# The gated delta rule of a two-block network: keys times state are subtracted from the values, and the inverse is applied once

## The chip, the core and the metric

The kernel runs on one core of one Trainium2 chip. The metric is the device time of one execution in microseconds (us), as the median of several runs. All arithmetic is float32. The engines are named as the profile names them: PE is the tensor engine (matrix products; PEld its weight loads), DVE the vector engine, ACT the scalar engine, POOL the GpSimd engine, SP the engine that issues most transfers.

## What is computed

The program is a whole network on 256 tokens of width 1024. A first block (dilated attention, a gated linear recurrence, two convolutional feed-forward layers) is followed by a second one: a mixer whose heads are half a gated delta rule and half a retention, and a gated feed-forward layer. The change touches only the delta rule, which has four heads of width 128 and runs over 512 positions (256 of context, 256 of the sequence), once forward and once backward:

```python
def gated_delta_rule(q, k, v, g, beta):
    ...
    kb = kc * bc[..., None]
    A = jnp.where(strict, jnp.einsum('nbhid,nbhjd->nbhij', kb, kc) * decay, 0.0)
    rhs = jnp.concatenate([vc * bc[..., None], kb * jnp.exp(G)[..., None]], axis=-1)
    sol = lax.linalg.triangular_solve(A + jnp.eye(CHUNK, dtype=A.dtype), rhs,
                                      left_side=True, lower=True, unit_diagonal=True)
    u, w = sol[..., :dv], sol[..., dv:]
    ...
    def step(S, xs):
        u_c, w_c, q_c, qk_c, k_c, gl = xs
        v_new = u_c - jnp.einsum('bhck,bhkv->bhcv', w_c, S)
        o = jnp.einsum('bhck,bhkv->bhcv', q_c, S) + jnp.einsum('bhij,bhjv->bhiv', qk_c, v_new)
        S = gl * S + jnp.einsum('bhck,bhcv->bhkv', k_c, v_new)
        return S, o
```

In words: with A the strictly triangular matrix of decayed key products, T the inverse of (I + A), beta the write strengths and exp(G) the decay since the start of the chunk, the new values of a chunk are T·(beta·V) − T·(beta·exp(G)·K)·S, where S is the 128x128 state. The same number is T·(beta·V − beta·exp(G)·(K·S)).

## The kernel before

The delta rule is worked in four steps of 128 positions (`STEPS`), each for two directions d (0 forward, 1 backward) and four heads. `TILE_OF[d][step]` says which tile of 128 positions a step takes; steps 0 and 1 are the context, steps 2 and 3 the sequence, and only these two give outputs. One `heads(bank, left, right)` is four 128x128x128 products into one bank of the accumulator memory `ps`; each float32 product shows as two records in the profile, so a call is x8 there, while a row of the instruction order counts it as x4.

For each step and direction the inverse T is built by doubling: inverses of 32x32 blocks come from an earlier stage and are spread into `X` by `expand` on DVE (L1968); `turn_inverse` on PE (L2492) transposes X into a bank, ACT copies it to `XTs` (`inverse_begin`, L1437); then two levels (`level_left`, `level_right`, L2502 and L2511) fill in the off-diagonal blocks of 32 and of 64. Between their products ACT copies (L1446, L1450), and DVE writes negated blocks back (`inverse_off`, L2033, after level 0, and `inverse_last`, L2039, after level 1).

With T at hand, the step before the change has three products. `key_rows` (DVE, L2068) makes the rows beta·exp(G)·K in `Rk`; `state_key_products` (PE, L2526) multiplies them with the inverse; ACT copies the result, negated, to `wT` (`state_keys`, L1453). `value_rows` (DVE, L2063) makes beta·V in `Rv`. `new_value_products` (PE, L2536) adds T·Rv and wT·St in the same bank, 4d+1. ACT copies that to `vnew` (`new_values`, L1458). Then `state_products` (L2565) and DVE's `new_state` (L2045, the update at L1963) carry the state `St` on; `between_tiles` and `within_tiles` (L2552, L2556) are the two parts of the outputs, which DVE's `outputs` (L2058, lines L1946 to L1951) adds up.

Every engine works through an order that is written out by hand. On PE it is the loop at L2587: while step s builds its inverse, the chain of step s − 1 (new values, state) runs between the levels. On DVE it is the loop at L2081. The order of one turn on PE is

```python
turn_inverse(step)
new_value_products(chain)
...
level_left(step, 0)
state_products(chain, 0)
level_right(step, 0)
state_products(chain, 1)
...
level_left(step, 1)
level_right(step, 1)
state_key_products(step)
```

where `chain` is step − 1, and the dots hold `between_tiles`, `late_scores` (L2570: the decay and score products of a later step) and `within_tiles`. After the loop come the new values of step 3, its outputs, the transposes of the retention output (`y_transposes`, L2476, which wait for `mixed`, signalled by DVE's `retention_norm`, L2017, and for the outputs of step 2), and then the output projection `p_mix2`, whose matrix products are at L620 and whose inputs DVE splits at L375 and L344. St lies, before the change, in a part of the keys' buffer `kT` that is no longer needed.

Of the kernel before, what the change touches and what calls it, by code (L numbers as in the profile page):

```python
# [9 lines left out]
ALU = mybir.AluOpType  # L10
# [3 lines left out]
P = 128  # L14
# [101 lines left out]
def build_program(nc, A, out):  # L116
    ctx = ExitStack()
    with ctx:
# [604 lines left out]
        def gain_ready(i):  # L723
# [78 lines left out]
        St = [kT[:, :, P * d:P * (d + 1)] for d in range(2)]  # L802
# [4 lines left out]
        X, XT0, XT1, Rk, Rv, wT, vnew = ([region(o + 512 * d, H4, P) for d in range(2)]  # L807
                                         for o in (23040, 24064, 25088, 10240, 13312, 14336, 32160))
# [280 lines left out]
        def _(act):  # L1089
# [363 lines left out]
            def state_keys(step):  # L1453
                for d in DIRS:
                    act.wait_ge(S_("wT"), nth(step - 1, d))
                    nc_a.activation(wT[d], B4(between_bank(step, d)), ACT.Copy, scale=-1.0).then_inc(S_("wT_out"), 1)

# [23 lines left out]
            state_keys(1)  # L1481
# [6 lines left out]
            state_keys(2)  # L1488
# [5 lines left out]
            state_keys(3)  # L1494
# [46 lines left out]
        def _(dve):  # L1541
# [526 lines left out]
            def key_rows(step, d):  # L2068

                t = TILE_OF[d][step]  # L2070
                factor = small[:, 176 + 4 * d:180 + 4 * d]
                v.tensor_tensor(factor, beta[:, t, 4 * d:4 * d + 4], EX[:, C_GE if d else C_LE, t, 4 * d:4 * d + 4], ALU.mult).then_inc(S_("beg"), 1)
                dve.wait_ge(S_("beg"), nth(step - 1, d))
                v.tensor_tensor(Rk[d], kn[:, t, :, :], bc(factor), ALU.mult).then_inc(S_("Rk"), 1)
# [6 lines left out]
            for step in range(1, STEPS):  # L2081
                for d in DIRS:
                    expand(step, d)
                for d in DIRS:
                    if step > 1:
                        dve.wait_ge(S_("wT"), nth(step - 2, d))
                    key_rows(step, d)
# [13 lines left out]
                if step == 3:  # L2101
                    retention_norm(0)
                inverse_last(step)
            outputs(2)
# [51 lines left out]
        def _(pe):  # L2156
# [369 lines left out]
            def state_key_products(step):  # L2526

                for d in DIRS:
                    inverse_ready(step, d)
                if step < STEPS - 1:  # L2530
                    pe.wait_ge(S_("decay"), 2 * TT2 + 2 + later(step + 1, 1))
                for d in DIRS:
                    pe.wait_ge(S_("Rk"), nth(step - 1, d))
                    heads(between_bank(step, d), Rk[d], XTs[step % 2][d]).then_inc(S_("wT"), 1)

            def new_value_products(step):  # L2536

                for d in DIRS:
                    pe.wait_ge(S_("Rv"), nth(step, d))
                    if step == 0:  # L2540
                        inverse_ready(0, d)
                        pe.wait_ge(S_("o_out"), 4)
                        heads(4 * d + 1, XTs[0][d], Rv[d]).then_inc(S_("vnew"), 1)
                    else:
                        pe.wait_ge(S_("wT_out"), nth(step - 1, d))
                        pe.wait_ge(S_("state"), nth(step - 1, d))
                        for h in range(H4):
                            mm(ps[:, 4 * d + 1, h * P:(h + 1) * P], XTs[step % 2][d][:, h, :], Rv[d][:, h, :], True, False)
                            last = mm(ps[:, 4 * d + 1, h * P:(h + 1) * P], wT[d][:, h, :], St[d][:, h, :], False, True)
                        last.then_inc(S_("vnew"), 1)  # L2550
# [19 lines left out]
            def late_scores(step):  # L2570

                for d in DIRS:
# [3 lines left out]
                    else:  # L2576
                        pe.wait_ge(S_("wT_out"), nth(0, d))
# [9 lines left out]
            for step in range(1, STEPS):  # L2587
# [17 lines left out]
                level_left(step, 1)  # L2605
                level_right(step, 1)
                state_key_products(step)
            new_value_products(3)
            between_tiles(3)
# [145 lines left out]
```

## Time and profile before

| | |
|---|---|
| median of 3 runs | 1347.32 us (1344.45 to 1348.63) |
| the profiled execution, its own time | 1342.24 us |
| its span, first to last instruction | 1339.8 us |
| PE busy | 1263.2 us (94% of the span) |
| DVE busy | 911.9 us (68%) |
| ACT busy | 698.9 us (52%) |
| the delta rule's four steps | about 1036 to 1107 us of the span |
| PE, granted clock, mean | 0.981 of full speed |

A line of the trace in order of time gives the start in us from the span's start, the time in us, the engine, the line, the operation, what is written and read, its shape, and the number of records merged in it; in brackets, where there is one, the idle time of the engine ahead of it and what ended that. The line L208 is a helper through which most plain products go, so these are told apart by shape and by place: 128x128 is a `heads` call, 128x32 a level 0, 128x64 a level 1.

### The profile page before, as it was taken

What the parts mean: (1) busy time and instruction counts of PE and PEld (TensorE: products, weight loads), DVE (VectorE), ACT (ScalarE), POOL (GpSimd) and SP (SyncE); (2) the same over time, 40 slices, a digit from 0 to 9 for tenths busy, and PEclk for the clock granted to TensorE, in tenths of its full rate; (3) what the DMA queues carried; (4) which work ended last, traced back from release to release, by engine and by line L of the source; (5) the groups of instructions that cost most, each with busy time, mean ns of one, the idle gap of its engine ahead of it and who ended that gap; (6) DMA issues with size and microseconds to landing.
All of it is one profiled execution on the core that took longest, in us unless ns stands there. A gap on an engine that the chain in (4) does not pass through costs nothing.

```text
span 1339.8 us, 19324 instructions
## 1 busy us (share of the span) xinstructions
PE 1263.2 (94%) x7808; PEld 1083.2 (81%) x7808; DVE 911.9 (68%) x1411; ACT 698.9 (52%) x1138; POOL 75.8 (6%) x126
## 2 busy tenths in 40 slices
PE   7999999989999999989999999999996798899997
PEld 6999989768888887977888877786875786788885
DVE  4464553447888757576888876755898676766665
ACT  5444544446666645666666755334441444455553
POOL 1000000010000001001000001021011201000000
PEclk9999999999999999989999999999997899899999
DMA  9753334656555557337555557112542005555551
GB/s 366 295 189 126 126 133 182 211 180 254 188 188 187 184 195 267 126 126 299 188 189 188 189 189 266 70 63 81 187 168 57 2 2 203 201 192 191 192 199 49
DMA packets 31718, 230.74 MB, mean 172 GB/s; under 512 B 11000, under 2 KB 14704, under 8 KB 18704
## 3 DMA queue, kind: packets, MB, share of 16 engines
q1 hardware_dynamic: 25568, 218.14, 45.2%
q10 hardware_dynamic: 5056, 7.73, 1.6%
q0 software_dynamic: 1008, 3.67, 0.7%
q8 instruction: 61, 1.00, 0.3%
q14 instruction: 25, 0.20, 0.0%
HBM read 225.82 MB, written 3.71 MB: 171 GB/s over the span
## 4 chain that ended last, share of the span: by engine, by line
PE 78%; DVE 11%; ACT 6%; issue 2%; DMA 1%; POOL 1%; SPq 0%; DVEq 0%; POOLq 0%; ACTq 0%
PE ps L436 19%; PE ps L620 16%; PE ps L499 10%; PE ps L440 10%; PE ps L208 8%; PE ps L488 4%; PE ps L587 4%; DVE parts L344 3%; PE ps L559 3%; PE ps L531 3%; ACT parts L340 2%; DMA ring<-in_W 1%; DVE arena L1650 1%; DVE arena L290 1%; DVE hall L297 1%
## 5 line engine op out<-in xcount | busy, mean ns | idle before, releaser
L344 DVE TENSOR_TENSOR parts<-ring,parts 128x1024 fp32r<-128x1024 f32 x354 | 432.2, 1226 | 270.7 <-ACT parts L340 195.2
L340 ACT ACTIVATE parts<-ring 128x1024 fp32r<-128x1024 f32 x354 | 372.8, 1057 | 294.4 <-PE ps L440 102.5
L436 PE MATMUL ps<-hall,parts 128*128 128x512 f32 x1120 | 395.1, 397 | 5.5 <-DVE hall L293 3.7
L440 PE MATMUL ps<-hall,parts 128*128 128x256 f32 x1120 | 314.9, 281 | 0.0
L620 PE MATMUL ps<-parts 128*128 128x512 f32 x1128 | 264.9, 394 | 12.1 <-DVE parts L375 11.8
L620 PEld LDWEIGHTS ps<-parts 128*128 128x128 f32 x1128 | 212.0, 190 | 62.4 <-DVE parts L375 15.8
L436 PEld LDWEIGHTS ps<-hall,parts 128*128 128x128 f32 x1120 | 210.9, 188 | 57.6 <-issue 3.3
L440 PEld LDWEIGHTS ps<-hall,parts 128*128 128x128 f32 x1120 | 212.8, 190 | 0.0
L208 PE MATMUL ps<-arena 128*128 128x128 f32 (+4 forms) x982 | 117.4, 285 | 26.0 <-issue 12.2
L499 PE MATMUL ps<-hall,parts 128*128 128x256 f32 x1152 | 140.7, 284 | 0.0
L499 PEld LDWEIGHTS ps<-hall,parts 128*128 128x128 f32 x1152 | 139.0, 192 | 0.6 <-DVE parts L344 0.5
L208 PEld LDWEIGHTS ps<-arena 128*128 128x128 f32 (+3 forms) x982 | 107.8, 183 | 33.1 <-issue 17.7
L1650 DVE SCALAR_TENSOR_TENSOR arena<-arena,par 128x255 f32<-128x255 f32 (+1 forms) x192 | 80.0, 480 | 18.4 <-ACT arena L1179 17.6
L587 PE MATMUL ps<-parts,hall 128*128 128x512 f32 x336 | 83.6, 404 | 3.7 <-DVE parts L344 3.6
L587 PEld LDWEIGHTS ps<-parts,hall 128*128 128x128 f32 x336 | 63.2, 191 | 20.4 <-DVE parts L344 5.4
L488 PE MATMUL ps<-parts,hall 128*128 128x512 f32 x288 | 67.0, 392 | 1.3 <-DVE hall L297 0.8
L312 POOL TENSOR_SCALAR smallp<-small 128x1 f32<-128x1 f32 x24 | 10.7, 446 | 985.4 <-ACT arena L673 610.9
L488 PEld LDWEIGHTS ps<-parts,hall 128*128 128x128 f32 x288 | 53.6, 188 | 13.9 <-DVE parts L344 2.9
L559 PE MATMUL ps<-hall,parts 128*128 128x512 f32 (+1 forms) x288 | 58.3, 362 | 4.6 <-issue 2.8
L559 PEld LDWEIGHTS ps<-hall,parts 128*128 128x128 f32 x288 | 48.3, 193 | 13.6 <-issue 5.1
L1179 ACT ACTIVATE arena<-arena,par 128x256 f32<-128x256 f32 x96 | 49.6, 588 | 0.2 <-DVE arena L419 0.2
L531 PE MATMUL ps<-hall,parts 128*128 128x256 f32 x384 | 47.4, 285 | 1.9 <-DVE hall L297 1.8
(214 smaller groups left out, 1060.9 us busy)
## 6 DMA issues: line engine op xcount, KB each, us to landing
ring<-in_W SPq DMA_DIRECT2D x100, 2048.0 KB, 8.1
arena<-distance_tables SPq DMA_DIRECT2D x8, 384.0 KB, 7.7
gains<-in_gains POOLq DMA_DIRECT2D x5, 512.0 KB, 7.5
ring<-in_W SPq DMA_DIRECT2D x4, 512.0 KB, 8.7
arena<-in_gate_w ACTq DMA_DIRECT2D x1, 2048.0 KB, 10.3
matrices<-arena ACTq DMA_DIRECT2D x8, 256.0 KB, 2.8
x<-in_x SPq DMA_DIRECT2D x2, 512.0 KB, 4.6
gates<-in_ada_gate_b POOLq DMA_DIRECT2D x2, 512.0 KB, 6.4
```

What stands on the lines that cost most here:

```text
L208: return nc.tensor.matmul(o, l, r, start=start, stop=stop)
L340: return nc.scalar.activation(unit_weights(n, 0, weights), weights, ACT.Copy)
L344: return nc.vector.tensor_tensor(unit_weights(n, 1, weights), weights, unit_weights(n, 0, weights), ALU.subtract)
L436: last = nc.tensor.matmul(ps[:, b, :].rearrange("p (a b) -> p a b", a=2), w[:, 0, :], hparts[:, :, k, :], start=k == 0, stop=False)
L440: last = nc.tensor.matmul(ps[:, b, 0:S], w[:, 1, :], hparts[:, 0, k, :], start=False, stop=k == KT - 1)
L488: last = nc.tensor.matmul(ps[:, banks[t], :], hparts[:, x_part, k, t * P:(t + 1) * P], parts[:, u % NPARTS, w_part, w0:w0 + 512], start=k ...
L499: last = nc.tensor.matmul(ps[:, banks[n // 2], (n % 2) * S:(n % 2 + 1) * S], parts[:, u % NPARTS, w_part, k * P:(k + 1) * P], hparts[:, x_ ...
L531: last = nc.tensor.matmul(ps[:, 4 + 2 * (i % 2) + n // 2, (n % 2) * S:(n % 2 + 1) * S], parts[:, u % NPARTS, w_part, k * P:(k + 1) * P], h ...
L559: last = nc.tensor.matmul(o, parts[:, u % NPARTS, w_part, k * P:(k + 1) * P], h, start=k == 0 and x_part == 1, stop=k == KT - 1 and w_part ...
L587: last = nc.tensor.matmul(ps[:, b, :], hall[:, t // TT, x_part, k, t % TT * P:(t % TT + 1) * P], parts[:, u % NPARTS, w_part, w0:w0 + 512] ...
L620: last = nc.tensor.matmul(ps[:, 2 * t + half, :], parts[:, n % NPARTS, x_part, D + t * P:D + (t + 1) * P], parts[:, n % NPARTS, w_part, w0 ...
L1650: last = v.scalar_tensor_tensor(dst, src, pcol("ffn_conv_w", (layer * 3 + tap) * 48 + ft), dst, ALU.mult, ALU.add)
```

## The change

The state is now multiplied with the keys themselves, which needs no inverse. DVE subtracts that from the values, and the inverse is applied to the difference. `Rk`, `wT`, `state_keys` and `key_rows` go. New are `key_factor` (the small product −beta·exp(G), four columns), `state_key_products(step, d)` (one `heads` call: the keys' tile times St, into bank 4d+1) and `remaining_values` on DVE, four `scalar_tensor_tensor` instructions of 128x128, one for each head: bank 4d+1 times the factor's column, plus `Rv`, into `Rv`. `new_value_products` becomes one `heads` call for each direction. St gets the space that Rk had. On PE the two calls of `state_key_products` stand before and after the last product of the inverse; on DVE the two `remaining_values` stand before and after `inverse_last`; and after the last step `between_tiles(3)` comes ahead of the new values.

```diff
@@ -799,13 +799,12 @@
         later_tiles = [region(16384 + 512 * i, H4, P) for i in range(6)]
         rkdec, rPm, rSt = (later_tiles[2 * i:2 * i + 2] for i in range(3))
         kdec = [region(11264 + 512 * d, H4, P) for d in range(2)]
-        St = [kT[:, :, P * d:P * (d + 1)] for d in range(2)]
         ETs = {2: [vT[:, :, P * d:P * (d + 1)] for d in range(2)], 3: rET}
         E = rET
         y2 = [region(27136, TT, H4, P), region(28160, TT, H4, P)]
         lvl = region(29184, 2, P)
-        X, XT0, XT1, Rk, Rv, wT, vnew = ([region(o + 512 * d, H4, P) for d in range(2)]
-                                         for o in (23040, 24064, 25088, 10240, 13312, 14336, 32160))
+        X, XT0, XT1, St, Rv, vnew = ([region(o + 512 * d, H4, P) for d in range(2)]
+                                         for o in (23040, 24064, 25088, 10240, 13312, 32160))
         XTs = (XT0, XT1)
         Yc = [row[:, 0, 128 * l:128 * l + H4 * (BLK << l)].rearrange("p (h n) -> p h n", h=H4) for l in range(LEVELS)]
         AB_BANK, SUMS_BANK = 0, 7
@@ -1450,11 +1449,6 @@
                         last = nc_a.activation(XTs[step % 2][d][out_at, :, in_at], compact(z_bank, l, out_at), ACT.Copy, scale=-1.0)
                 last.then_inc(S_("XT_in"), 1)
 
-            def state_keys(step):
-                for d in DIRS:
-                    act.wait_ge(S_("wT"), nth(step - 1, d))
-                    nc_a.activation(wT[d], B4(between_bank(step, d)), ACT.Copy, scale=-1.0).then_inc(S_("wT_out"), 1)
-
             def new_values(step):
                 for d in DIRS:
                     act.wait_ge(S_("vnew"), nth(step, d))
@@ -1478,20 +1472,17 @@
             output_decay(2)
             inverse_level(1, 1)
             head_squares(1, 1)
-            state_keys(1)
             inverse_begin(2)
             new_values(1)
             inverse_level(2, 0)
             output_decay(3)
             inverse_level(2, 1)
             high_ahead(act, p_mix2.first)
-            state_keys(2)
             inverse_begin(3)
             new_values(2)
             inverse_level(3, 0)
             inverse_level(3, 1)
             high_ahead(act, p_mix2.first + 1)
-            state_keys(3)
             new_values(3)
             y_out(0)
             y_out(1)
@@ -2065,13 +2056,24 @@
                 t = TILE_OF[d][step]
                 v.tensor_tensor(Rv[d], vT[:, :, t * P:(t + 1) * P], bc(beta[:, t, 4 * d:4 * d + 4]), ALU.mult).then_inc(S_("Rv"), 1)
 
-            def key_rows(step, d):
+            def key_factor(step, d):
 
                 t = TILE_OF[d][step]
                 factor = small[:, 176 + 4 * d:180 + 4 * d]
-                v.tensor_tensor(factor, beta[:, t, 4 * d:4 * d + 4], EX[:, C_GE if d else C_LE, t, 4 * d:4 * d + 4], ALU.mult).then_inc(S_("beg"), 1)
+                if step > 1:
+                    dve.wait_ge(S_("remaining"), nth(step - 2, d))
+                v.scalar_tensor_tensor(factor, beta[:, t, 4 * d:4 * d + 4], -1.0, EX[:, C_GE if d else C_LE, t, 4 * d:4 * d + 4],
+                                       ALU.mult, ALU.mult).then_inc(S_("beg"), 1)
+
+            def remaining_values(step, d):
+
                 dve.wait_ge(S_("beg"), nth(step - 1, d))
-                v.tensor_tensor(Rk[d], kn[:, t, :, :], bc(factor), ALU.mult).then_inc(S_("Rk"), 1)
+                dve.wait_ge(S_("Rv"), nth(step, d))
+                dve.wait_ge(S_("kS"), nth(step - 1, d))
+                for h in range(H4):
+                    last = v.scalar_tensor_tensor(Rv[d][:, h, :], B4(4 * d + 1)[:, h, :], small[:, 176 + 4 * d + h:177 + 4 * d + h],
+                                                  Rv[d][:, h, :], ALU.mult, ALU.add)
+                last.then_inc(S_("remaining"), 1)
 
             for d in DIRS:
                 value_rows(0, d)
@@ -2082,9 +2084,7 @@
                 for d in DIRS:
                     expand(step, d)
                 for d in DIRS:
-                    if step > 1:
-                        dve.wait_ge(S_("wT"), nth(step - 2, d))
-                    key_rows(step, d)
+                    key_factor(step, d)
                 for d in DIRS:
                     dve.wait_ge(S_("vnew"), nth(step - 1, d))
                     value_rows(step, d)
@@ -2100,7 +2100,9 @@
                 new_state(step - 1, 1)
                 if step == 3:
                     retention_norm(0)
+                remaining_values(step, 0)
                 inverse_last(step)
+                remaining_values(step, 1)
             outputs(2)
             retention_norm(1)
             low_ahead(dve, p_mix2.first)
@@ -2523,31 +2525,21 @@
                             last = mm(compact(0, l, in_at, h), Yc[l][:, h, :], X[d][:, h, out_at], True, True)
                 last.then_inc(S_("Z"), 1)
 
-            def state_key_products(step):
+            def state_key_products(step, d):
+
+                pe.wait_ge(S_("state"), nth(step - 1, d))
+                heads(4 * d + 1, tile(kT, TILE_OF[d][step]), St[d]).then_inc(S_("kS"), 1)
+
+            def new_value_products(step):
 
                 for d in DIRS:
                     inverse_ready(step, d)
-                if step < STEPS - 1:
-                    pe.wait_ge(S_("decay"), 2 * TT2 + 2 + later(step + 1, 1))
-                for d in DIRS:
-                    pe.wait_ge(S_("Rk"), nth(step - 1, d))
-                    heads(between_bank(step, d), Rk[d], XTs[step % 2][d]).then_inc(S_("wT"), 1)
-
-            def new_value_products(step):
-
-                for d in DIRS:
-                    pe.wait_ge(S_("Rv"), nth(step, d))
                     if step == 0:
-                        inverse_ready(0, d)
+                        pe.wait_ge(S_("Rv"), nth(0, d))
                         pe.wait_ge(S_("o_out"), 4)
-                        heads(4 * d + 1, XTs[0][d], Rv[d]).then_inc(S_("vnew"), 1)
                     else:
-                        pe.wait_ge(S_("wT_out"), nth(step - 1, d))
-                        pe.wait_ge(S_("state"), nth(step - 1, d))
-                        for h in range(H4):
-                            mm(ps[:, 4 * d + 1, h * P:(h + 1) * P], XTs[step % 2][d][:, h, :], Rv[d][:, h, :], True, False)
-                            last = mm(ps[:, 4 * d + 1, h * P:(h + 1) * P], wT[d][:, h, :], St[d][:, h, :], False, True)
-                        last.then_inc(S_("vnew"), 1)
+                        pe.wait_ge(S_("remaining"), nth(step - 1, d))
+                    heads(4 * d + 1, XTs[step % 2][d], Rv[d]).then_inc(S_("vnew"), 1)
 
             def between_tiles(step):
                 for d in DIRS:
@@ -2574,7 +2566,6 @@
                     if step == 2:
                         pe.wait_ge(S_("o_out"), 4)
                     else:
-                        pe.wait_ge(S_("wT_out"), nth(0, d))
                         pe.wait_ge(S_("Pm"), later(2, d))
                     decay_transposed(d, 4 * d + 3)
                     t = TILE_OF[d][step]
@@ -2603,10 +2594,13 @@
                 if chain >= 2:
                     within_tiles(chain)
                 level_left(step, 1)
+                state_key_products(step, 0)
                 level_right(step, 1)
-                state_key_products(step)
+                state_key_products(step, 1)
+            for d in DIRS:
+                inverse_ready(3, d)
+            between_tiles(3)
             new_value_products(3)
-            between_tiles(3)
             pe.wait_ge(S_("mixed"), 2)
             pe.wait_ge(S_("o_out"), 4 + later(2, 1))
             y_transposes(0)
```

PE, the end of step 2's inverse and the start of the next turn. In the order before, 64x64 products on arena alone are the left ones of level 1 and those on row,arena its right ones:

```order
L208 MATMUL ps<-arena 64x64 x8
L208 MATMUL ps<-row,arena 64x64 x8
L208 MATMUL ps<-arena 128x128 x8
L2499 MATMUL ps<-cst,arena 128x128 x8
L208 MATMUL ps<-arena 128x128 x24
L208 MATMUL ps<-arena 32x32 x16
```

The same place after:

```order
L208 MATMUL ps<-arena 64x64 x8
L208 MATMUL ps<-arena 128x128 x4
L208 MATMUL ps<-row,arena 64x64 x8
L208 MATMUL ps<-arena 128x128 x4
L2501 MATMUL ps<-cst,arena 128x128 x8
L208 MATMUL ps<-arena 128x128 x16
L208 MATMUL ps<-arena 32x32 x16
```

The eight products between the inverse and the transposes (L2499, L2501) are split around the right ones, and the run behind the transposes (new values, and here the first part of the outputs) is shorter by eight.

DVE at the same place, from the state's first update to the next step's values, before (L2043 is `inverse_last`, L1973 `expand`, L2072 and L2074 `key_rows`, L2066 `value_rows`):

```order
L1963 SCALAR_TENSOR_TENSOR arena<-arena,ps 128x128 x4
L2036 TENSOR_SCALAR arena<-ps 32x4x32 x4
L1963 SCALAR_TENSOR_TENSOR arena<-arena,ps 128x128 x4
L2043 TENSOR_SCALAR arena<-ps 64x4x64
L1973 TENSOR_TENSOR arena<-arena 128x512 x2
L2072 TENSOR_TENSOR small<-arena 128x4
L2074 TENSOR_TENSOR arena<-arena,small 128x512
L2072 TENSOR_TENSOR small<-arena 128x4
L2074 TENSOR_TENSOR arena<-arena,small 128x512
L2066 TENSOR_TENSOR arena<-arena 128x512 x2
```

And after (L2074 is now `remaining_values`, L2034 `inverse_last`, L1964 `expand`, L2065 `key_factor`, L2057 `value_rows`):

```order
L1954 SCALAR_TENSOR_TENSOR arena<-arena,ps 128x128 x4
L2027 TENSOR_SCALAR arena<-ps 32x4x32 x4
L1954 SCALAR_TENSOR_TENSOR arena<-arena,ps 128x128 x4
L2074 SCALAR_TENSOR_TENSOR arena<-ps,small,arena 128x128 x4
L2034 TENSOR_SCALAR arena<-ps 64x4x64
L2074 SCALAR_TENSOR_TENSOR arena<-ps,small,arena 128x128 x4
L1964 TENSOR_TENSOR arena<-arena 128x512 x2
L2065 SCALAR_TENSOR_TENSOR small<-arena 128x4 x2
L2057 TENSOR_TENSOR arena<-arena 128x512 x2
```

The second group of four stands between the inverse's last block and `expand`, for which the transposes of the next step wait.

## Rows read from the trace of the kernel before

**Rows 1.** The page: busy time of each engine, and the chain that ended last, by engine.
```profile
PE 1263.2 (94%) x7808; PEld 1083.2 (81%) x7808; DVE 911.9 (68%) x1411; ACT 698.9 (52%) x1138; POOL 75.8 (6%) x126
...
PE 78%; DVE 11%; ACT 6%; issue 2%; DMA 1%; POOL 1%; SPq 0%; DVEq 0%; POOLq 0%; ACTq 0%
```
**Rows 2.** Stretches of the delta rule: length, busy time by engine, then PE's granted clock.
```profile
core 0: us, PE busy (x) PEld busy (x) DVE busy (x) ACT busy (x) POOL busy (x), PEclk, DMA share, GB/s
1052.00:1068.00 16.00, 14.30 (x228) 13.31 (x227) 7.46 (x16) 8.33 (x24) 4.12 (x4) 0.97 0.01 3
1068.00:1086.00 18.00, 16.99 (x255) 16.28 (x255) 11.82 (x29) 8.21 (x17) 3.98 (x3) 1.00 0.01 2
1086.00:1106.00 20.00, 18.76 (x268) 16.41 (x266) 17.84 (x41) 8.69 (x19) 0.00 (x0) 1.00 0.01 2
```
**Rows 3.** PE in order of time: step 1's last level, then step 2's turn.
```profile
1061.29 0.69 PE L208 MATMUL ps<-row,arena 128*64 128x64 f32 x16 [0.48 <-ACT row L1446]
1062.50 2.04 PE L208 MATMUL ps<-arena 128*128 128x128 f32 x16 [0.53 <-DVE arena L2043]
1064.38 1.04 PE L2499 MATMUL ps<-cst,arena 128*128 128x128 f32 x8
1065.25 5.21 PE L208 MATMUL ps<-arena 128*128 128x128 f32 x72
```
**Rows 4.** DVE in order of time, the same place.
```profile
1062.02 0.42 DVE L2043 TENSOR_SCALAR arena<-ps 64x256 f32<-64x256 f32 x1 [4.45 <-PE ps L208]
1062.36 1.28 DVE L1973 TENSOR_TENSOR arena<-arena 128x512 f32<-128x512 f32 x2
...
1064.78 0.69 DVE L2074 TENSOR_TENSOR arena<-arena,small 128x512 f32<-128x512 f32 x1
1067.24 0.69 DVE L2066 TENSOR_TENSOR arena<-arena 128x512 f32<-128x512 f32 x1 [1.77 <-PE ps L208]
...
1074.47 1.12 DVE L1963 SCALAR_TENSOR_TENSOR arena<-arena,ps 128x128 f32<-128x128 f32 x4
```
**Rows 5.** PE in order of time, from step 3's products to the output projection.
```profile
1093.86 7.49 PE L208 MATMUL ps<-arena 128*128 128x128 f32 x64 [0.62 <-DVE arena L2043]
1101.18 1.04 PE L2481 MATMUL ps<-cst,arena 128*128 128x128 f32 x8
1102.05 1.95 PE L208 MATMUL ps<-arena 128*128 128x128 f32 x16
...
1107.43 3.01 PE L620 MATMUL ps<-parts 128*128 128x512 f32 x12 [1.57 <-DVE parts L375]
```
**Rows 6.** DVE in order of time, the same stretch.
```profile
1089.08 1.19 DVE L2036 TENSOR_SCALAR arena<-ps 32x128 f32<-32x128 f32 x4
1090.30 1.12 DVE L1963 SCALAR_TENSOR_TENSOR arena<-arena,ps 128x128 f32<-128x128 f32 x4
1091.34 0.68 DVE L2022 TENSOR_TENSOR arena<-arena,small 128x512 f32<-128x512 f32 x1
...
1093.73 0.67 DVE L1946 COPY arena<-ps 128x512 f32<-128x512 f32 x1
...
1097.24 0.68 DVE L2022 TENSOR_TENSOR arena<-arena,small 128x512 f32<-128x512 f32 x1
...
1099.29 2.35 DVE L344 TENSOR_TENSOR parts<-ring,parts 128x1024 fp32r<-128x1024 f32 x2
1103.15 0.69 DVE L1949 TENSOR_TENSOR arena<-arena,ps 128x512 f32<-128x512 f32 x1 [1.50 <-PE ps L208]
```
**Rows 7.** PE's waits of 1.4 to 3 us: the first and the last of eleven.
```profile
189.66 0.89 PE L208 MATMUL ps<-arena 128*128 128x256 f32 x4 [2.00 <-ACT arena L1165]
...
1143.76 0.47 PE L436 MATMUL ps<-hall,parts 128*128 128x512 f32 x1 [2.58 <-DVE hall L293]
```
**Rows 8.** Stretches behind such waits, columns as in rows 2: the clock.
```profile
831.00:835.00 4.00, 3.78 (x10) 3.04 (x11) 3.86 (x10) 2.21 (x5) 0.00 (x0) 0.57 1.02 434
...
1145.00:1152.00 7.00, 6.14 (x17) 4.55 (x18) 6.29 (x12) 1.32 (x2) 0.00 (x0) 0.51 0.37 159
```

## The prediction

> **What bounds the kernel now.** I read the page first: PE is busy 94% of the span and carries 78% of the chain that ended last [rows 1]. Over the whole kernel, then, work taken from PE should count. But the change touches only the delta rule, so the second view is the table of stretches between 1052 and 1106 us. There PE is still the fullest engine, 14.3 of 16 and 17.0 of 18 us; from 1086 on DVE stands close beside it, 17.84 of 20 us against 18.76 [rows 2]. In these stretches the order in time tells more than the shares: who starts on whose end.
>
> At the end of step 1's inverse PE waits 0.48 us for ACT's copy ahead of the right products, and 0.53 us for DVE's `inverse_last` ahead of the keys' products [rows 3]. DVE sees the end of the right products at 1062.02; call this moment E. `inverse_last` and both `expand` follow, done by 1063.64 [rows 4], while PE works on 16 records until it starts the transposes at 1064.38, which is E + 2.36 [rows 3]. So `expand` is covered by the keys' products, and DVE has room later: 1.77 us idle before `value_rows` [rows 4]. At the tail DVE works without a pause from 1091.34 until it has split two units of weights, 1099.29 + 2.35 = 1101.64, then waits 1.50 us for PE's last delta products [rows 6]. The output projection starts at 1107.43 on DVE's word [rows 5].
>
> **What leaves PE.** I count in calls of four products, for each of the steps 1 to 3: before, two for keys times inverse and four for the new values; after, two for keys times state and two for the new values, so two less. The 16 records of two calls lie between 1062.50 and 1064.38, 0.94 us a call with its start [rows 3]; 64 records lie between 1093.86 and 1101.18, 0.91 a call [rows 5]. I take 0.9: off PE go 3 x 2 x 0.9 = 5.4 us, the whole prize in products.
>
> **What leaves ACT and DVE.** ACT loses six copies, DVE six 128x512 products of 0.69 us [rows 4], for which a factor of 128x4 stays. Both at nothing: DVE sat idle for 1.77 us right behind the last of them, until PE had the new values [rows 4], and ACT's copies were waited for by the new values alone, whose PE work in between is what goes.
>
> **What comes in on DVE.** `remaining_values` is in no row of before. It is four instructions of 128x128, one operand in the accumulator memory, a column as factor. The nearest row is the state's update of the same shape and operation, 1.12 us for four [rows 4, 6]. From below it is bounded by a 128x512 product of 0.69 us [rows 4] (DVE reads as many elements), from above by the four negated copies at 1.19 us [rows 6]. I take 1.12 and keep both ends.
>
> The Trainium skill, VectorE: DVE Perf Modes, section on the TRN2 errata, speaks against this form: its fixed cost is paid by each instruction, so that many small tiles cost more than one of 512 elements. By its figures four of 128 from the accumulator memory would be an estimated 1.03 us, one of 512 an estimated 0.66; with 1.03 the total below would be about 0.4 us better. The trace agrees in direction and is a little dearer.
>
> **Turn 1 to 2 and 2 to 3.** In the first half of the turn PE puts one call of 0.9 us where it waited 0.48 for ACT. E comes 0.42 later. The state is there by then: in step 2 its second update starts at 1074.47 [rows 4], and the call that needs it would run from about 1078.
> Behind E: the second keys-times-state call ends at E + 0.94. DVE has done `inverse_last` (0.34) by then and waits for it; `remaining_values` for the backward direction runs until E + 2.06, the first `expand` (half of 1.28 [rows 4]) until E + 2.70, the second until E + 3.34. PE's first transposes start at E + 2.70, take 0.44, the others run from 3.34 to 3.78; so PE waits 1.8 us and then 0.2 us, waits that aren't there before. Two calls of new values take 1.8, and the next left products start at E + 5.6. Before, they start 32 records behind 1065.25, about 3.58 us, at 1068.83 = E + 6.81. That is 1.2 us sooner, less 0.4 from the first half: **0.8 us a turn, 1.6 us for two**. Of two calls and two short waits (2.8 us a turn) 2.0 are given back, because `expand` now stands behind a product that PE makes last.
>
> **The tail.** Step 3's DVE chain is full already. From 1091.34, relative to PE's arrival, it reads: `retention_norm` 2.05 (as 1097.24 to 1099.29), `remaining_values` 1.12, `inverse_last` 0.34, `remaining_values` 1.12, outputs of step 2 3.51 (1093.73 to 1097.24), `retention_norm` 2.05, two weight splits 2.35 [rows 4, 6]. That is 12.5 us, and the outputs of step 3 can't start before 1103.9, where they started at 1103.15 behind PE [rows 6]: **0.7 us later**. PE's two calls saved here are worth nothing: PE would be through the new values of step 3 at 1091.34 + 2.05 + 1.12 + 0.34 + 3.6 = 1098.5 and then waits for `mixed` until about 1101.5, 3 us. The transposes, the last products (the first of them was used 1.1 us after 1102.05 [rows 5, 6]) then end just as DVE is free. DVE, not PE, sets the end.
>
> Sum without anything else: -1.6 + 0.7 = **-0.9 us**. With 0.69 for `remaining_values` each turn is 0.4 better and the tail 0.9, together -2.6; with 1.19 it is -0.7. What follows (projection, feed-forward) is the same work on the same transfers, started 0.9 us sooner.
>
> **The clock.** The new waits of PE have a price of their own. The trace has eleven waits of PE between 1.4 and 3 us; 189.66 with 2.00 is the first, 1143.76 with 2.58 the last [rows 7]. Behind four of them (300, 831, 970, 1144) the granted clock fell to half, 1.2 in place of 2.4 GHz: 0.57 over 831 to 835, 0.51 over 1145 to 1152 [rows 8]; behind seven, the 2.00 at 189.66 among them, it stayed. A spell holds 3.6 us of PE work at half speed at least (3.78 busy of 4), and gives 1.8 us away; the longest one holds 6.1 and costs 3. The new waits are three: 1.8 and 1.8, and 3 at the tail. Three of the nine waits of 2.0 and less were followed by a spell, so I give each short one a third, and the long one 0.6 (of the two above 2.0, one was, and it is longer than both). No spell: 0.67 x 0.67 x 0.4 = 0.18; exactly one: 0.67 x 0.67 x 0.6 + 2 x 0.33 x 0.67 x 0.4 = 0.45; two or three the rest.
>
> **The cases.** The profiled execution took 1342.24 us around its span of 1339.8, 5 us under the median of 1347.32; the sums are differences in it, and I lay them on the median.
> A, one spell more: -0.9 + 1.8 = +0.9, **1348.2 us**, chance 0.42, my forecast.
> B, no spell more: -0.9, 1346.4 us, chance 0.25 (a little over the product above, as PE is dense around the two short waits).
> C, two or three spells, the slower side: +2.7 to +4.5, 1350.0 to 1351.8 us, chance 0.18. It decides against the change as soon as one wait of the three is followed by half clock and passes 0.3% only with all three, or with one as long as that of 1145 to 1152.
> D, PE's saving arrives, since the profile's page has PE as the bound: the waits for `expand` and for `mixed` aren't there or are short; -2.6 (the cheap `remaining_values`) to -5.4, 1341.9 to 1344.7 us, chance 0.09. For it speaks the 78% of the chain, against it the order of DVE, in which `expand` stands behind `remaining_values`.
> E, the spell at 1145 to 1152 goes away because all before it has moved: -0.9 - 3.1 = -4.0, 1343.3 us, chance 0.06. That it was there at all hangs on one wait of 2.58 us.
> The order of instructions shows that the change does what it says, so that is no case.
>
> 0.3% of the median is 4.0 us, about what a measurement here can tell from no change: faster is below 1343.3, slower above 1351.4. Faster takes two thirds of D and half of E, 0.09, and 0.02 for what the runs scatter; slower a third of C, 0.06, and 0.03 likewise. The range holds A and B, most of C and the better part of D and E: 1343.0 to 1351.0.
>
> **What would show it.** In the profile after: PE idle for 1.8 us, on DVE's `expand`, ahead of the transposes of steps 2 and 3; DVE's four-instruction groups at 1.12 us; the left products of the next step 5.6 us behind the end of the right ones; DVE busy without a pause from `retention_norm` to the outputs of step 3, and PE waiting some 3 us for `mixed`; the projection's first product at 1106 to 1107. Wrong would be: PE's transposes starting within a microsecond of the keys' call (then D), a wait of ACT's copies in place of DVE's, or a granted clock of 1.0 through 1064 to 1107 (then B, not A).

## The result and the profile after

| | before | after |
|---|---|---|
| median of 12 runs | 1346.65 us (1344.39 to 1350.22) | 1350.26 us (1346.13 to 1354.71) |
| ratio to before | | 1.0034, 95% interval 1.0018 to 1.0049 |
| profiled execution, its own time | 1342.24 us | 1354.71 us |
| delta rule, from the inverse's first transposes (L2499, L2501) to the projection's first product (L620) | 71.33 us | 75.88 us |
| PE, granted clock, mean | 0.981 | 0.974 |

The changed kernel is slower by about 4.6 us by the ratio, 3.6 by the medians, some 0.3%; the interval leaves out no change. The last row but one is the measure used below; I call it the stage. Its start is 1036.10 in the trace before and 1045.34 after, though everything ahead of it is the same program text. So 9 us of the difference between the two spans say nothing of the change: the profiled execution of the changed kernel happens to be the slowest of its twelve, and that of the kernel before is faster than all twelve of its median.

The stage is 4.55 us longer. PE after, the lines that answer to [rows 3] and [rows 5]:

```profile
1071.05 0.69 PE L208 MATMUL ps<-row,arena 128*64 128x64 f32 x16
1071.66 1.16 PE L208 MATMUL ps<-arena 128*128 128x128 f32 x8
1074.83 1.34 PE L2501 MATMUL ps<-cst,arena 128*128 128x128 f32 x8 [2.01 <-DVE arena L1964]
1075.96 4.92 PE L208 MATMUL ps<-arena 128*128 128x128 f32 x56
...
1091.65 1.17 PE L2501 MATMUL ps<-cst,arena 128*128 128x128 f32 x8 [2.00 <-DVE arena L1964]
...
1105.31 5.02 PE L208 MATMUL ps<-arena 128*128 128x128 f32 x40
1113.36 1.97 PE L2483 MATMUL ps<-cst,arena 128*128 128x128 f32 x8 [3.02 <-DVE arena L2015]
1115.12 2.68 PE L208 MATMUL ps<-arena 128*128 128x128 f32 x16
...
1121.22 1.15 PE L620 MATMUL ps<-parts 128*128 128x512 f32 x4 [1.57 <-DVE parts L375]
```

The waits are where they were forecast: 2.01 and 2.00 us for `expand`, 3.02 for the retention's norm. DVE in the same stretch, beside [rows 4]:

```profile
1071.26 1.13 DVE L2074 SCALAR_TENSOR_TENSOR arena<-ps,small,arena 128x128 f32<-128x128 f32 x4 [4.46 <-PE ps L208]
1072.30 0.41 DVE L2034 TENSOR_SCALAR arena<-ps 64x256 f32<-64x256 f32 x1
1072.95 1.13 DVE L2074 SCALAR_TENSOR_TENSOR arena<-ps,small,arena 128x128 f32<-128x128 f32 x4 [0.24 <-PE ps L208]
1073.99 1.28 DVE L1964 TENSOR_TENSOR arena<-arena 128x512 f32<-128x512 f32 x2
```

And the table of stretches, columns as in [rows 2], where the stretches of 4 us begin within 0.4 us of the ends of the three waits:

```profile
1064.00:1075.00 11.00, 8.99 (x155) 8.41 (x155) 6.03 (x17) 4.31 (x16) 4.12 (x4) 1.00 0.01 2
1075.00:1079.00 4.00, 4.00 (x23) 3.88 (x22) 1.12 (x4) 1.79 (x3) 0.00 (x0) 0.58 0.01 4
1079.00:1092.00 13.00, 11.00 (x198) 10.13 (x198) 10.14 (x29) 4.86 (x11) 3.98 (x3) 1.00 0.01 1
1092.00:1096.00 4.00, 4.00 (x24) 3.88 (x23) 0.94 (x4) 1.73 (x3) 0.00 (x0) 0.59 0.00 0
1096.00:1113.00 17.00, 14.30 (x225) 13.22 (x224) 16.08 (x42) 4.97 (x11) 0.00 (x0) 1.00 0.01 2
1113.00:1117.00 4.00, 3.65 (x19) 3.65 (x20) 2.63 (x4) 1.80 (x4) 0.00 (x0) 0.57 0.00 0
```

All three waits are followed by a spell of half clock, 1.2 in place of 2.4 GHz: a mean of 0.58 over 4 us is 3.4 us at 0.5 and the rest at 1.0. PE is busy in them, so half of that time is what each costs: 1.7, 1.7 and, less dense, 1.6, an estimate of 5.0 us together. 75.88 - 5.0 = 70.9, against 71.33 before: by this estimate the stage would be 0.4 us shorter without the three spells. Both kernels have a fourth spell in the stage, of 10.2 us in step 0; it is the same in both, and the comparison leaves it out until the last two experiments.

Two theories stood at this point. Theory C (after case C of the prediction): the three new waits bring the half clock, and this is what makes the kernel slower. Rival N: that the spells stand behind them is chance, and the loss lies elsewhere.

### The profile page after: what moved, and what is told of

Same layout as the page of the kernel before. It is cut to its first block, busy times and chain, and to the rows that moved or that the text cites. A ratio compares the mean times of both kernels' runs of the same rounds, so it can differ in the third digit from the quotient of the medians.

```text
span 1352.9 us, 19242 instructions
## 1 busy us (share of the span) xinstructions
PE 1272.0 (94%) x7760; PEld 1085.2 (80%) x7760; DVE 914.0 (68%) x1429; ACT 696.0 (51%) x1132; POOL 76.1 (6%) x126
## 4 chain that ended last, share of the span: by engine, by line
PE 78%; DVE 12%; ACT 6%; issue 2%; DMA 1%; POOL 1%; SPq 0%; DVEq 0%; POOLq 0%; ACTq 0%
PE ps L436 18%; PE ps L620 16%; PE ps L499 10%; PE ps L440 9%; PE ps L208 8%; PE ps L488 4%; PE ps L587 4%; DVE parts L344 3%; PE ps L559 3%; PE ps L531 3%; ACT parts L340 2%; DMA ring<-in_W 1%; DVE arena L1641 1%; DVE arena L290 1%; DVE arena L1942 1%
## 5 line engine op out<-in xcount | busy, mean ns | idle before, releaser
L620 PE MATMUL ps<-parts 128*128 128x512 f32 x1128 | 266.3, 396 | 12.0 <-DVE parts L375 11.7
L620 PEld LDWEIGHTS ps<-parts 128*128 128x128 f32 x1128 | 213.2, 191 | 62.5 <-DVE parts L375 15.4
```

The costliest lines, as they stand in the source:

```text
L620: last = nc.tensor.matmul(ps[:, 2 * t + half, :], parts[:, n % NPARTS, x_part, D + t * P:D + (t + 1) * P], parts[:, n % NPARTS, w_part, w0 ...
```

## The experiments

All of them were timed against runs of the kernel before on the same chip. Their stages, in one table; but for the rows e1 and e2 the spell in step 0 is in all of them and isn't named in it:

| kernel | stage, us | half clock behind its waits | ratio to before |
|---|---|---|---|
| before | 71.33 | none in steps 1 to 3 | |
| after, three traces | 75.88, 75.89, 75.88 | 9 of 9 | 1.0034 (1.0018 to 1.0049), 1.0038 (1.0018 to 1.0058) |
| a1, two waits filled | 72.69 | tail only | 1.0035 (1.0019 to 1.0051) |
| a2, all three filled | 71.16 | none | 1.0003 (0.9986 to 1.0020) |
| a3, expand first | 68.07 | none | 1.0004 (0.9984 to 1.0023) |
| d1, norms early | 72.38 | both turns | 1.0007 (0.9989 to 1.0026) |
| b1, expand first, norms early | 66.36 | none | 0.9975 (0.9955 to 0.9995) |
| c1 (second trace: c3), before with idle DVE work | 78.55, 78.47 | second wait, both times | 1.0074 (1.0045 to 1.0102) |
| c2, the same, waits filled | 76.96 | none | 1.0058 (1.0036 to 1.0080) |
| e1, before, step 0 filled | 69.63 | 3.4 us in place of 10.2 in step 0 | 0.9972 (0.9959 to 0.9986) |
| e2, b1 with step 0 filled | 63.47 | none | 0.9952 (0.9933 to 0.9970) |

### The changed kernel again

> The changed kernel as it is, for a second trace beside its variants. Theory C (the three new waits of PE, 2 us ahead of the transposes of steps 2 and 3 and 3 us for the retention's norm, are followed by spells of half clock at about 1.8 us each, on top of -0.9): 3 to 4.5 us slower than before, and again half clock behind at least two of the three. Rival N (the spells behind them in the first trace were chance; what is slower lies elsewhere, in spells of other stages): the stage from the inverse's first transposes to the projection is within 1 us of the 71.3 us of before in this trace, and the clock is 1.0 there.

> A third look at the changed kernel, for how often its three waits are followed by half clock (six of six so far). If each is a chance of a third, as predicted, six of six has a chance of one in 700, and here one of three is to be expected; if they are sure at this length and place, all three again, stage 75.9 us.

Median 1352.25 us of 12 runs beside 1345.08 of before. The third trace (a4) is of a single execution, which took 1347.75 us beside a median of 1347.22 of before, so it gives no ratio. The stage is 75.89 and 75.88, and the three waits are followed by half clock in both traces again; in the third trace, stretches of 3.4 us at each:

```profile
1068.60:1072.00 3.40, 3.40 (x19) 3.40 (x18) 0.77 (x2) 1.79 (x3) 0.00 (x0) 0.55 0.02 5
1085.60:1089.00 3.40, 3.40 (x19) 3.40 (x19) 0.69 (x1) 1.70 (x3) 0.00 (x0) 0.56 0.00 0
1106.40:1109.80 3.40, 3.19 (x15) 3.20 (x16) 2.42 (x3) 1.79 (x4) 0.00 (x0) 0.51 0.00 0
```

Nine of nine: not a third each. But they aren't nine throws: the three traces repeat each other. In each the spells begin 0.84 us behind the end of the first wait, 1.08 us behind that of the second and 0.14 us ahead of that of the third, to within 0.01 us. They are three places, each seen three times, so the chance of one in 700 that is worked out above for six of six doesn't hold. Rival N falls for the stage. The one run of a0 that was 10 us faster than its median (1341.42) also had the highest mean clock of the twelve, 0.982 against 0.973 to 0.977; which of its spells were missing can't be said without a trace.

### The waits filled with products

> The changed kernel with 8 products of keys by keys into an unused bank, 1.8 us, put into the two waits ahead of the transposes of steps 2 and 3, so that PE works where it waited. Nothing else moves. Theory C: the clock stays at 1.0 behind both, 3 to 3.6 us come back from the changed kernel, and it stands at about +0.9 us against before (the tail's spell is left). Rival N, or any theory in which products are what costs: no gain, at or above the changed kernel's +3.6 us.

```diff
                 level_right(step, 1)
                 state_key_products(step, 1)
+                if step < STEPS - 1:
+                    pe.wait_ge(S_("decay"), 2 * TT2 + 2 + later(step + 1, 0))
+                    for _ in range(2):
+                        heads(3, tile(kT, 0), tile(kT, 0))
```

> The same, and 8 such products also in the wait for the retention's norm at the tail, behind the outputs of step 2. Theory C: no spell of half clock from 1064 us to the projection; the sum without spells is left, -0.9 us against before. Rival N: as the one before, +3.6 us or more.

The edit of a1, and at the tail:

```diff
+            pe.wait_ge(S_("o_out"), 4 + later(2, 1))
+            for _ in range(2):
+                heads(3, tile(kT, 0), tile(kT, 0))
             pe.wait_ge(S_("mixed"), 2)
-            pe.wait_ge(S_("o_out"), 4 + later(2, 1))
             y_transposes(0)
```

The stretches of both, the first with two of the waits filled, the second with all three:

```profile
1063.00:1108.00 45.00, 41.57 (x584) 38.85 (x582) 33.76 (x94) 17.33 (x44) 7.19 (x7) 1.00 0.01 2
1108.00:1112.00 4.00, 3.94 (x21) 3.94 (x22) 2.57 (x4) 1.80 (x4) 0.00 (x0) 0.57 0.00 0
```

```profile
1061.00:1113.00 52.00, 48.88 (x643) 44.37 (x642) 40.55 (x109) 22.46 (x60) 7.50 (x7) 1.00 0.04 7
```

With useless work where PE had waited, the clock stays at 1.00, and it falls only behind the wait that was left. The stage goes from 75.9 to 72.69 and 71.16: 3.2 us for two spells, 1.5 for the third. PE does more and the stage is shorter; in the traces the clock alone goes that way. The ratio follows for a2 (1.0003). For a1 it doesn't: 1.0035 is 4.7 us (2.6 to 6.9), while its stage is 1.4 us above before. I come back to this at the end of the next section.

### expand ahead of the second remaining values

> The changed kernel with DVE's expand of the next step moved ahead of the second group of remaining values, right behind the inverse's last block. By the order of the trace the transposes then start as soon as the keys-times-state call is through, the new values of the second direction 0.1 us late at most: each turn 1.8 to 2.0 us shorter. Theory C (waits and spells both go): -0.9 - 3.6 = -4.5 us against before without a spell at the tail, -2.7 with one. Rival N (waits go, spells have nothing to do with them): +3.6 - 3.6 = 0 against before. If the wait is only passed on to the new values, whose factor rows now come 1.3 us later: +1 to +3.6.

```diff
                 inverse_last(step)
+                if step < STEPS - 1:
+                    for d in DIRS:
+                        expand(step + 1, d)
                 remaining_values(step, 1)
```

with the call of `expand` at the loop's head left for step 1 only. PE ahead of step 2's transposes, and its last wait:

```profile
1063.77 1.17 PE L2505 MATMUL ps<-cst,arena 128*128 128x128 f32 x8 [0.64 <-DVE arena L1964]
1064.77 3.43 PE L208 MATMUL ps<-arena 128*128 128x128 f32 x56
...
1097.67 1.09 PE L2487 MATMUL ps<-cst,arena 128*128 128x128 f32 x8 [3.01 <-DVE arena L2015]
```

The two waits shrink from 2.0 to 0.6 us, the new values are not late, and no spell follows. The stage is 68.07, 3.26 us under before; forecast were 2.7 with a spell at the tail and 4.5 without. There was none this time, behind a wait of 3.01 us that was followed by one in each trace of the changed kernel and of a1. So the tail's wait is not sure to bring it. Where the three traces of the changed kernel repeat each other, this one lies otherwise: its spell in step 0 begins 5.39 us behind the start of the stage, theirs 6.43 to 6.44. The ratio says no difference from before, 1.0004, with an interval that reaches to 2.2 us faster only: here, too, the stage looks better than the whole.

### The retention's norms one step earlier

> The changed kernel with the retention's norms alone moved, expand as it is. If DVE sets the tail and the long wait causes the spell behind it: 2.0 us and 1.6 us of half clock go, the two turns' waits and spells stay: stage 75.9 - 3.3 to 3.7 = 72.4 us. If the tail's spell was chance, or the norms delay the remaining values of step 2: 73.9 us or more.

```diff
-                if step == 3:
-                    retention_norm(0)
+                if step > 1:
+                    retention_norm(step - 2)
...
             outputs(2)
-            retention_norm(1)
```

> The changed kernel with expand moved ahead of the second remaining values, and the retention's norms (three DVE instructions of 0.7 us for each tile) one step earlier each, the first into step 2, where DVE waits 2.06 us, the second into the place of the first. If DVE sets the tail's end (the prediction's step): 2.0 us off the tail, and PE's 3 us wait for the norm becomes one of about 1 us for the outputs of step 2, with no spell of half clock behind it. Stage from the first transposes to the projection: 68.1 - 2.0 = 66.0 us, and 5.3 us faster than before over all. Rival P (PE's products and their latencies set the tail): the stage stays at 68.

d1 has a stage of 72.38, forecast 72.4: 3.5 us less than the changed kernel, 1.6 of them the tail's spell. Its two turns are unchanged, waits and spells both. b1, this edit and a3's together, has 66.36 (forecast 66.0). Its tail on PE and on DVE:

```profile
1102.51 1.06 PE L2486 MATMUL ps<-cst,arena 128*128 128x128 f32 x8 [1.06 <-DVE arena L1942]
```

```profile
1101.24 1.13 DVE L1942 SCALAR_TENSOR_TENSOR arena<-ps,arena 128x128 f32<-128x128 f32 x4
1102.28 2.35 DVE L344 TENSOR_TENSOR parts<-ring,parts 128x1024 fp32r<-128x1024 f32 x2
1104.55 0.68 DVE L1940 TENSOR_TENSOR arena<-arena,ps 128x512 f32<-128x512 f32 x1
```

DVE goes from the outputs of step 2 through two weight splits to those of step 3 without waiting: it sets the tail's end, and 2.05 us less for it were 1.7 us less for the stage (68.07 to 66.36). Rival P, that PE's latencies set it, falls. The whole kernel is 0.25% faster than before (0.05 to 0.45%). The stage is 4.97 us shorter, near the 5.4 us of products that the change takes off PE: in this order of DVE most of the prize comes through. No run moved the norms in the kernel before; there DVE waited 1.50 us for PE at the tail [rows 6], so I expect nothing from it, but that isn't shown.

### The same waits without the change

> The kernel before, with ten idle DVE instructions of 128x128 that nobody reads ahead of expand for steps 2 and 3, so that PE waits there as it does in the changed kernel, while it has all its products. Theory C (a wait of this length at this place is followed by half clock, whatever the algorithm): two waits of 1.5 to 2.2 us, both followed by a spell of 1.7 us, stage 71.3 + 4 + 3.4 = 78.7 us. Rival A (the clock falls because the changed kernel has fewer products): the waits and no spells, 75.3 us.

```diff
             for step in range(1, STEPS):
+                if step > 1:
+                    for _ in range(10):
+                        link(v.scalar_tensor_tensor(block_tmp[:, 0:P], cst[:, C_LE, :], EX[:, C_ONE, 0, 0:1], cst[:, C_GE, :], ALU.mult, ALU.add))
                 for d in DIRS:
                     expand(step, d)
```

> A second look at the kernel before with idle DVE instructions ahead of expand, whose two waits of 2.5 us were followed by half clock once in two. If it is chance behind each wait, again one or two of two; if the place decides (the first never, the second always), the second alone, stage 78.6 us.

The waits came out at 2.51 us, both:

```profile
1070.43 1.17 PE L2502 MATMUL ps<-cst,arena 128*128 128x128 f32 x8 [2.51 <-DVE arena L1973]
...
1088.86 1.17 PE L2502 MATMUL ps<-cst,arena 128*128 128x128 f32 x8 [2.51 <-DVE arena L1973]
```

The stretches at the first and behind the second, in the same trace:

```profile
1070.00:1074.00 4.00, 3.57 (x32) 3.48 (x32) 2.99 (x7) 1.72 (x3) 0.00 (x0) 1.00 0.02 4
1090.00:1094.00 4.00, 4.00 (x24) 4.00 (x23) 1.58 (x4) 1.26 (x3) 0.00 (x0) 0.57 0.00 0
```

The clock fell behind the second and not behind the first, and the second trace shows the same. So a wait of PE at this place can bring half clock with all the old products in place (rival A falls), but it need not: 2.51 us ahead of step 2 went unpunished twice, where the changed kernel's 2.0 us did not three times. Length alone doesn't decide.

> The same, with 8 products into an unused bank in each of the two waits. Theory C: the clock stays at 1.0, the idle instructions' delay alone is left, stage about 75.3 us. Otherwise as the one before, 78.7.

The filler is 8 products a wait, into bank 1, behind the state that was read from it. Clock 1.00 from 1060 to 1116, stage 76.96, 1.6 less than c1: the one spell. The waits themselves cost the other 5.6 us, not 4 (they were longer than planned).

### Step 0, without the change and with it

> The kernel before, with 16 products into an unused bank (3.6 us) in PE's 4.1 us wait in step 0, ahead of its last right products, behind which 10.2 us of half clock stand in the traces, with 3.3 us of PE work lost to it. Nothing else moves. Theory C at another place, without the change: those 10.2 us at half clock shrink or go, 71.3 - 3.3 = 68.0 us for the stage, 3.3 us faster. If the low clock there has another cause than the wait: stage 71.3, no change; if the filler runs late into the right products, up to +0.5.

```diff
             for l in range(LEVELS):
                 level_left(0, l)
+                if l == 1:
+                    pe.wait_ge(S_("o_out"), 4)
+                    for _ in range(4):
+                        heads(3, tile(kT, 3), tile(kT, 3))
                 level_right(0, l)
```

> The changed kernel with expand and norms moved and the same 16 products in step 0: the version of which most is expected. Theory C: the two gains add up, stage 66.4 - 3.3 = 63.1 us, 8 us faster than before. Otherwise as without the filler, 66.4 and 5 us.

In the kernel before, half clock stands from 1042.6 to 1052.9 in step 0. It begins behind a wait of 1.20 us that ends at 1040.70, inside the next one of 4.08 us (1041.4 to 1045.5):

```profile
1042.00:1053.00 11.00, 6.58 (x40) 6.05 (x40) 8.91 (x19) 3.81 (x13) 0.00 (x0) 0.53 0.01 1
```

e1 puts 16 idle products into the second of them. Half clock then holds 3.4 us in place of 10.2, and the filler itself takes 6.01 us with the left products, where it takes 4.45 in e2 at full clock. The spell now begins at 1044.3, with the left products ahead of the filler, and ends within it: it is shortened, not prevented. The stage is 69.63, 1.7 less (forecast 3.3), the ratio 0.9972, which is 3.8 us (1.9 to 5.5): here the whole gains more than the stage. e2 adds the same products to b1. There no spell is left in the stage, and the filler runs at full clock:

```profile
1041.00:1105.00 64.00, 56.09 (x893) 50.52 (x893) 54.60 (x139) 29.37 (x82) 12.57 (x11) 1.00 0.03 6
```

63.47 us, forecast 63.1; median 1340.46 beside 1347.22 of before, ratio 0.9952. This version beats both kernels, by 6.5 us against before (4.0 to 9.0 by the ratio's interval). In the order in which it came, the change gives next to nothing even without spells (a2, 0.2 us of the stage). With DVE's order put right it gives 5.0, and step 0 filled another 2.9.

## Why the prediction was right or wrong

It was wrong: the time lies in the range, 1350.26 against 1343.0 to 1351.0, but the forecast was +0.9 us with "no difference" at 0.8, and the measurement shows a difference to the slower side, a ratio of 1.0034 where 1.0007 was forecast. Case C came true, to which I had given 0.18 and 1350.0 to 1351.8 us.

**The mechanism** held step by step. PE's products fell by two calls in each step; `remaining_values` takes 1.12 to 1.13 us, as taken from the state's update; `expand` behind it holds the transposes back, 2.0 us; DVE works from the norm at 1102.95 on without a pause but for 0.17 us; PE waits 3.02 us for the norm.

**The step that failed** is the chance of a spell: "I give each short one a third, and the long one 0.6". I had pooled eleven waits of one trace as if they were throws of the same coin. In all three traces of the changed kernel all three waits were followed by half clock. The next step failed too, by its own numbers: those chances leave 0.37 for two or three spells, and case C got 0.18, for which the only reason given is that PE is dense around the two short waits. The fourteen traces that there are now say what was missing: the same wait, at the same place of the same program text, has its own frequency. The one near 190 us (2.00 in [rows 7]) was followed by half clock in 1 of 14, the one near 831 to 839 (1.63) in 3, the one near 518 to 524 (1.79) in 5, the one near 970 to 979 (1.9) in 10, the one near 908 to 916 (2.85), which was spared in the trace of before, in 12. One trace gives one throw for each place, and the three new places had none. What sets one place apart from another stays open: no run varied it. The price of a spell, 1.8 us, was a little high (1.6 to 1.7 by the rows; in a1 and a2 1.6, 1.6 and 1.5 came back). With three sure spells the sum would have been -0.9 + 5.0 = +4.1, close to the 4.55 of the stage.

**The turns' gain** of 0.8 us each was mis-sized, too. a2, in which no spell disturbs, has a stage of 71.16, 0.2 us less than before in place of 0.9. From the right products of step 1 to those of step 2 it takes 15.21 us there (1067.31 to 1082.52), before 15.63 (1061.29 [rows 3] to 1076.92): 0.4 a turn. The rows of a2, and of before:

```profile
1067.31 0.69 PE L208 MATMUL ps<-row,arena 128*64 128x64 f32 x16
...
1082.52 0.69 PE L208 MATMUL ps<-row,arena 128*64 128x64 f32 x16
```

```profile
1076.92 0.69 PE L208 MATMUL ps<-row,arena 128*64 128x64 f32 x16 [0.48 <-ACT row L1446]
```

The terms, from the changed kernel's first trace: DVE starts the second `remaining_values` not 0.94 but 1.17 us behind E (1071.78, when ACT began on the same products, to 1072.95), though PE is free for the next call after 0.9; and PE starts the transposes 0.84 us after `expand` has begun (1073.99 to 1074.83), where I had 0.64, half of the pair. Between engines I had counted pitches and left the ends out. Together 0.4 us a turn. **The tail** came at +0.6 in a2, forecast +0.7 (from step 3's right products, 1097.72, to the projection, 1112.79, it is 15.07 us, before 14.88; to these 0.2 us come 0.4 for the call of step 3 that now stands ahead of its right products).

**Cases A and B** were not seen in the stage in any trace of the changed kernel. **Case D** had its reason rightly against it: the page's 78% of PE in the chain didn't help. But its gain exists: one edit of the order brings 3.3 us in the stage (a3), two bring 5.0 (b1). **Case E**: the spell at 1145 us stayed in all 14 traces, 3.4 or 6.8 us long. In 13 of them it begins within 2.6 us of the end of the same wait, in b1 only 6.3 us behind it; a single wait was no sign of chance there.

**What stays open** is the rest of the kernel. a3's stage is 3.3 us shorter than before while its ratio shows nothing (up to 2.2 us faster, 3.1 slower), and a1's whole is 1.2 us more than its stage explains even at the interval's near end. In the profiled executions the stage begins between 1036.0 and 1045.3 us behind the same instructions, and the spells ahead of it differ in place and number, also between kernels of equal text up to there. The mean clock that is kept with each run tells a part. One minus it, times the run's time, is an estimate of what half clock takes from a run: 30.0 us on average in a1, 29.0 in a3, 27.0 in the kernel before that was timed with them. Of a1's 3.0 us more its stage holds 1.7 (the tail's spell), of a3's 2.0 none. So 1.3 and 2.0 us are half clock elsewhere, a part of the 3.3 and 3.8 us by which whole and stage differ, and not much more than the scatter of such means (0.6 and 1.1 us). Whether some variants meet more spells by chance, or by how they begin, these runs don't tell, nor where the rest goes.

## What to carry to other kernels

Taking products from the busiest engine is worth what its neighbours let through: ask of each new operation on the vector engine what stands behind it in that engine's order, and put first what the tensor engine waits for next. A new wait of 2 us on the tensor engine may cost nearly twice its length, as the clock that falls behind it took another 1.6 to 1.7 us here; where a wait can't be avoided, idle products in it can pay. And a frequency pooled over the waits of one trace says little of a wait at a new place: take the dear case as likely, or measure.

## What the runs showed of the hardware

- A spell of half clock of 3.4 us behind a wait of 2.0 us costs 1.6 to 1.7 us; idle products in the wait, with nothing else changed, keep the granted clock at 1.00 (a1, a2, c2) and made the stage 4.7 us shorter with three waits filled.
- In fourteen traces the same wait is followed by half clock almost always at one place and almost never at another: 12 of 14 near 908 us (2.85 us), 1 of 14 near 190 us (2.00), 0 of 2 and 2 of 2 at the two waits of 2.51 us in c1. Its length alone doesn't tell.
- A vector instruction that waits for a call of four 128x128 float32 products starts 1.17 us behind the copy on ACT that waits for the small products ahead of that call (1.18 in the next turn), while the call occupies PE for 0.9.
